# Gate matrices loaded in every second slot, and ten cache-copy pieces moved from up-projections to down-projections

## The edit

Gate matrices are loaded in slots 0, 2, 4 and 6 only, the slots whose mixer has another layer than the slot before; TensorE waits for the load of the even slot. The ten pieces 6 to 15 of the cache copy leave the up-projections of slots 4 to 7. One goes behind down 4 of each of the slots 4 to 7, and six go between the down-projections of slot 8. The waits in PIECES follow. Unchanged lines are mostly cut.

```diff
@@ -187,52 +187,52 @@
-        "kvk:0 stat:O1 kvv n1:O0 kvk:1 q:0 n1:O1 q:1 n1:O2 q:2 n1:O3 q:3 stat:O2 q:4 n2:O q:5 gw q:6 q:7 up:0 up:1 up:2 up:3 up:4 up:5 up:6 up:7 up:8 cache:6 "
-        "up:9 xr:0 up:10 kvh up:11 up:12 xr:1 up:13 up:14 up:15 up:16 up:17 up:18 xr:2 xrh:0 up:19 xrh:1 up:20 cache:7 xr:3 up:21 up:22 up:23 up:24 up:25 "
+        "kvk:0 stat:O1 kvv n1:O0 kvk:1 q:0 n1:O1 q:1 n1:O2 q:2 n1:O3 q:3 stat:O2 q:4 n2:O q:5 gw q:6 q:7 up:0 up:1 up:2 up:3 up:4 up:5 up:6 up:7 up:8 "
+        "up:9 xr:0 up:10 kvh up:11 up:12 xr:1 up:13 up:14 up:15 up:16 up:17 up:18 xr:2 xrh:0 up:19 xrh:1 up:20 xr:3 up:21 up:22 up:23 up:24 up:25 "
-        "conv:2 gate:1 lexpa:1 ats:0 down:3 xrh:3 lscan:1 cast:2 lexpm:1 xr:6 conv:3 xr:7 gate:2 ate:0 lexpa:2 cast:3 down:4 lexpm:2 ats:1 down:5 "
+        "conv:2 gate:1 lexpa:1 ats:0 down:3 xrh:3 lscan:1 cast:2 lexpm:1 xr:6 conv:3 xr:7 gate:2 ate:0 lexpa:2 cast:3 down:4 cache:6 lexpm:2 ats:1 down:5 "
-        "kvk:0 stat:O1 kvv n1:O0 kvk:1 q:0 n1:O1 q:1 n1:O2 q:2 n1:O3 q:3 stat:O2 q:4 n2:O q:5 gw q:6 q:7 up:0 up:1 up:2 up:3 up:4 up:5 up:6 up:7 up:8 cache:8 "
-        "up:9 xr:0 up:10 kvh up:11 up:12 xr:1 up:13 up:14 up:15 up:16 cache:9 up:17 up:18 xr:2 xrh:0 up:19 xrh:1 up:20 xr:3 up:21 up:22 up:23 up:24 cache:10 up:25 "
+        "kvk:0 stat:O1 kvv n1:O0 kvk:1 q:0 n1:O1 q:1 n1:O2 q:2 n1:O3 q:3 stat:O2 q:4 n2:O q:5 gw q:6 q:7 up:0 up:1 up:2 up:3 up:4 up:5 up:6 up:7 up:8 "
+        "up:9 xr:0 up:10 kvh up:11 up:12 xr:1 up:13 up:14 up:15 up:16 up:17 up:18 xr:2 xrh:0 up:19 xrh:1 up:20 xr:3 up:21 up:22 up:23 up:24 up:25 "
-        "conv:2 gate:1 lexpa:1 down:3 ats:0 xrh:3 lscan:1 cast:2 lexpm:1 xr:6 conv:3 xr:7 gate:2 ate:0 lexpa:2 cast:3 down:4  lexpm:2 ats:1 "
+        "conv:2 gate:1 lexpa:1 down:3 ats:0 xrh:3 lscan:1 cast:2 lexpm:1 xr:6 conv:3 xr:7 gate:2 ate:0 lexpa:2 cast:3 down:4 cache:7  lexpm:2 ats:1 "
-        "kvk:0 stat:O1 kvv n1:O0 kvk:1 q:0 n1:O1 q:1 n1:O2 q:2 n1:O3 q:3 stat:O2 q:4 n2:O q:5 gw q:6 q:7 up:0 up:1 up:2 up:3 up:4 up:5 up:6 up:7 up:8 cache:11 "
-        "up:9 xr:0 up:10 kvh up:11 up:12 xr:1 up:13 up:14 up:15 up:16 cache:12 up:17 up:18 xr:2 xrh:0 up:19 xrh:1 up:20 xr:3 up:21 up:22 up:23 up:24 cache:13 up:25 "
+        "kvk:0 stat:O1 kvv n1:O0 kvk:1 q:0 n1:O1 q:1 n1:O2 q:2 n1:O3 q:3 stat:O2 q:4 n2:O q:5 gw q:6 q:7 up:0 up:1 up:2 up:3 up:4 up:5 up:6 up:7 up:8 "
+        "up:9 xr:0 up:10 kvh up:11 up:12 xr:1 up:13 up:14 up:15 up:16 up:17 up:18 xr:2 xrh:0 up:19 xrh:1 up:20 xr:3 up:21 up:22 up:23 up:24 up:25 "
-        "conv:2 down:2 gate:1 lexpa:1 down:3 ats:0 xrh:3 lscan:1 cast:2 lexpm:1 xr:6 conv:3 xr:7 gate:2 ate:0 lexpa:2 cast:3 down:4 lexpm:2 ats:1 "
+        "conv:2 down:2 gate:1 lexpa:1 down:3 ats:0 xrh:3 lscan:1 cast:2 lexpm:1 xr:6 conv:3 xr:7 gate:2 ate:0 lexpa:2 cast:3 down:4 cache:8 lexpm:2 ats:1 "
-        "kvk:0 stat:O1 kvv n1:O0 kvk:1 q:0 n1:O1 q:1 n1:O2 q:2 n1:O3 q:3 stat:O2 q:4 n2:O q:5 gw q:6 q:7 up:0 up:1 up:2 up:3 up:4 up:5 up:6 up:7 up:8 cache:14 "
-        "xr:0 up:9 up:10 kvh up:11 xr:1 up:12 up:13 up:14 up:15 up:16 up:17 up:18 xrh:0 up:19 xr:2 up:20 cache:15 xr:3 up:21 up:22 up:23 up:24 up:25 up:26 "
+        "kvk:0 stat:O1 kvv n1:O0 kvk:1 q:0 n1:O1 q:1 n1:O2 q:2 n1:O3 q:3 stat:O2 q:4 n2:O q:5 gw q:6 q:7 up:0 up:1 up:2 up:3 up:4 up:5 up:6 up:7 up:8 "
+        "xr:0 up:9 up:10 kvh up:11 xr:1 up:12 up:13 up:14 up:15 up:16 up:17 up:18 xrh:0 up:19 xr:2 up:20 xr:3 up:21 up:22 up:23 up:24 up:25 up:26 "
-        "gate:1 conv:2 lexpa:1 down:3 ats:0 xrh:3 lscan:1 cast:2 lexpm:1 xr:6 conv:3 xr:7 ate:0 gate:2 lexpa:2 cast:3 down:4 ats:1 lexpm:2 down:5 "
+        "gate:1 conv:2 lexpa:1 down:3 ats:0 xrh:3 lscan:1 cast:2 lexpm:1 xr:6 conv:3 xr:7 ate:0 gate:2 lexpa:2 cast:3 down:4 cache:9 ats:1 lexpm:2 down:5 "
-        "up:17 up:18 up:19 up:20 up:21 up:22 up:23 up:24 up:25 up:26 up:27 up:28 up:29 up:30 up:31 upend down:0 down:1 down:2 down:3 down:4 down:5 "
-        "down:6 down:7 stat:D1 n1:D0 n1:D1 n1:D2 n1:D3"
+        "up:17 up:18 up:19 up:20 up:21 up:22 up:23 up:24 up:25 up:26 up:27 up:28 up:29 up:30 up:31 upend down:0 down:1 down:2 cache:10 down:3 cache:11 down:4 cache:12 cache:13 down:5 cache:14 "
+        "down:6 cache:15 down:7 stat:D1 n1:D0 n1:D1 n1:D2 n1:D3"
 PIECES = [("q", 0, 5), ("q", 0, 6), ("S", 3, 1), ("T", 0), ("q", 0, 7), ("T", 1),
-          ("u", 4, 8, 1), ("u", 4, 20, 1), ("u", 5, 8, 1), ("u", 5, 16, 1), ("u", 5, 24, 1),
-          ("u", 6, 8, 1), ("u", 6, 16, 1), ("u", 6, 24, 1), ("u", 7, 8, 1), ("u", 7, 20, 1)]
+          ("f", 4, 4), ("f", 5, 4), ("f", 6, 4), ("f", 7, 4),
+          ("f", 8, 2), ("f", 8, 3), ("f", 8, 4), ("f", 8, 4), ("f", 8, 5), ("f", 8, 6)]
@@ -768,7 +768,7 @@
         def gate(s, g):
-            pe.wait_ge(gates_in.at(s))
+            pe.wait_ge(gates_in.at(s - s % 2))
             pe.wait_ge(xcb_ok.at(s, g))
@@ -1595,7 +1595,7 @@
         def gw(s):
             p, l = mixer_of(s)
-            if s:
+            if s and mixer_of(s - 1)[1] != l:
                 if mixer_of(s - 1)[0] == 0:

```

## What the kernel has to compute

```
for l in range(DEPTH):                      # 2 layers, prompt and sample group alike
    h = rmsnorm(x)
    x_r, q, k, v, g = split(h @ w_in[l])    # 1024 -> 4608
    xc = causal_dwconv(x_r)                 # width 4
    r = sigmoid(blockdiag(xc, lru_wr[l]) + br); i = sigmoid(blockdiag(xc, lru_wi[l]) + bi)
    a = exp(-8 * r * softplus(-lam)); lru = linear_scan(a, sqrt(1 - a*a) * i * xc)
    attn = sliding_window_attention(q, k, v)          # 128 keys
    m = (sigmoid(g_A) * (lru @ w_lru_o[l]) + sigmoid(g_B) * (attn @ w_attn_o[l])) @ w_out[l]
    x = x + rmsnorm(m)
    u = causal_dwconv(rmsnorm(x) @ w_up[l])           # 1024 -> 8192, width 3
    x = x + rmsnorm((gelu(u_gate) * u_val) @ w_down[l])
# sample group: the new key and value windows are the last 128 rows of (cache, new rows)
s_win_k = concat(cache_win_k, k)[:, -128:]; s_win_v = concat(cache_win_v, v)[:, -128:]
```

## The kernel as it stood

| | before |
|---|---|
| median of 3 runs | 2645.79 us |
| profiled execution, its own time | 2647.69 us |
| its span, slowest core (core 6) | 2646.1 us |
| spans of the 8 cores | 2625.0 to 2646.1 us |
| mean granted TensorE clock | 0.979 to 0.985 |
| o_sk<-ck and o_sv<-cv, issue to landing, median | 8.1 and 8.2 us, 8 of each |
| gatesw<-gates_r, issue to landing, median | 18.1 us, 8 loads |
| wslot<-wup_r, issue to landing, median | 12.7 us, 256 loads |

### Profiler output for the unedited kernel

One profiled execution on the slowest core, in us unless ns is written; L12 is line 12 of the kernel. 1 busy time (PEld: TensorE's weight loads), 2 busy tenths in 40 slices (PEclk: granted clock), 3 DMA queues, 4 the chain that ended last, 5 costly groups with the idle time before them and its releaser, 6 DMA issues.

```text
span 2646.1 us, 46807 instructions; the slowest of 8 cores (2625.0 to 2646.1 us)
## 1 busy us (share of the span) xinstructions
PE 2477.4 (94%) x14512; PEld 1201.5 (45%) x14512; DVE 1830.5 (69%) x3262; ACT 1577.8 (60%) x2681; POOL 692.6 (26%) x1260
## 2 busy tenths in 40 slices
PE   6799999999979999999999999999999999998897
PEld 3455445444435544544444444444444444443343
DVE  5757778468774687765788477774887568883891
ACT  5845559455764554955568455784558565683551
POOL 2313641123331166212231122211222113211230
PEclk9999999999989999999999999999999999999898
DMA  9799897999969888899998999989999999989686
GB/s 200 142 169 176 141 171 149 174 165 157 166 127 180 160 145 161 148 191 193 157 175 160 180 192 162 162 169 192 169 170 171 183 184 169 161 161 183 138 157 136
DMA packets 126976, 439.59 MB, mean 166 GB/s; under 512 B 15248, under 2 KB 21776, under 8 KB 126224
## 3 DMA queue, kind: packets, MB, share of 16 engines
q0 software_dynamic: 92160, 335.59, 76.9%
q1 hardware_dynamic: 33424, 100.06, 13.1%
q10 hardware_dynamic: 1152, 0.96, 0.1%
HBM read 733.65 MB, written 46.56 MB: 295 GB/s over the span
## 4 chain that ended last, share of the span: by engine, by line
PE 66%; DMA 11%; ACT 8%; issue 6%; DVE 5%; POOL 3%; DVEq 0%; ACTq 0%; SPq 0%; POOLq 0%
PE ps L633 61%; DMA wslot<-wup_r 4%; DMA wslot<-win_r 3%; DMA xin<-xp 3%; ACT Sb L1171 2%; PE ps L649 2%; ACT L937 1%; POOL cvs L1689 1%; PE ps L777 1%; DMA xin<-xspill 1%; POOL tmps L1687 1%; DVE h L1317 1%; PE ps L827 1%; PE ps L849 1%; DMA wslot<-wdn_r 1%
## 5 line engine op out<-in xcount | busy, mean ns | idle before, releaser
L633 PE MATMUL ps<-h,wslot 128*128 128x512 bf16 x6272 | 1431.7, 382 | 43.4 <-DMA wslot<-wup_r 19.1
L633 PEld LDWEIGHTS ps<-h,wslot 128*128 128x128 bf16 x6272 | 601.7, 98 | 749.5 <-issue 79.6
L1340 DVE SCALAR_TENSOR_TENSOR cvr<-ps,smalls,cvr 128x512 f32<-128x512 f32 x1024 | 700.4, 744 | 158.1 <-ACT cvr L1053 156.7
L1053 ACT ACTIVATE cvr<-ps,smalls 128x512 f32<-128x512 f32 x512 | 395.8, 780 | 285.1 <-PE ps L633 282.2
L633 PE MATMUL ps<-A,wslot 128*128 128x512 bf16 x2048 | 462.1, 384 | 12.2 <-DVE A L1352 6.9
L633 PEld LDWEIGHTS ps<-A,wslot 128*128 128x128 bf16 x2048 | 200.5, 99 | 259.4 <-issue 33.4
L1593 POOL DMA_DIRECT2D wslot<-wup_r x256 | 139.3, 547 | 577.8 <-PE ps L633 563.6
L1290 DVE TENSOR_TENSOR mbuf<-mbuf,rstd 128x512 f32<-128x512 f32 x128 | 82.3, 683 | 143.9 <-ACT rstd L965 143.9
L1352 DVE TENSOR_TENSOR A<-cvr 128x1024 bf16<-128x1024 f32 x128 | 168.3, 1316 | 10.7 <-ACT cvr L1064 10.7
L1224 ACT ACTIVATE sgt<-ps 128x512 f32<-128x512 f32 x120 | 70.7, 595 | 146.1 <-PE ps L633 139.6
L937 ACT ACT_TABLE_LOAD x112 | 143.7, 1283 | 9.0 <-issue 7.0
(11 more groups left out here) (170 smaller groups left out, 2664.8 us busy)
## 6 DMA issues: line engine op xcount, KB each, us to landing
wslot<-wup_r POOLq DMA_DIRECT2D x256, 512.0 KB, 12.7
wslot<-win_r POOLq DMA_DIRECT2D x144, 512.0 KB, 12.4
wslot<-wdn_r POOLq DMA_DIRECT2D x128, 512.0 KB, 10.7
xspill<-mbuf SPq DMA_DIRECT2D x48, 512.0 KB, 8.6
xin<-xspill SPq DMA_DIRECT2D x48, 512.0 KB, 12.5
xin<-xp SPq DMA_DIRECT2D x32, 512.0 KB, 14.1
wslot<-wlo_r POOLq DMA_DIRECT2D x32, 512.0 KB, 7.7
wslot<-wao_r POOLq DMA_DIRECT2D x32, 512.0 KB, 10.8
```

Of the source, the lines that this page charges most:

```text
L633: r = e.matmul(out(t), lhs(k), rhs(k), start=(k == 0), stop=(k == nk - 1))
L1053: e.activation(out=cvr[:, r, vg, 0:TP], in_=t[:, :], func=AF.Identity, scale=taps(l, 2, jj), bias=tapb(l, jj)).then_inc(cv_ok.tick(s, j, v ...
L1340: x = e.scalar_tensor_tensor(out=o, in0=t[:, :], scalar=taps(l, k, jj), in1=o, op0=ALU.mult, op1=ALU.add)
```

## Timing with the edit

Run time stayed within half a per cent, down by 0.23%.

The change takes 2642.01 us (median of 10 runs; the kernel before 2646.62 us beside it), a ratio of 0.9977 with a 95% interval of 0.9968 to 0.9987: about 6 us by the ratio, 4.6 us by the medians.

A forecast was written before the change was run, and what follows sets the result against it. It took full DMA engines in the up-projections of slots 4 to 7, beside a TensorE 94% busy, as the bound. 2645.8 - 9 us recovered + 1.5 us in the last slot gave about 2638; predicted 2638.5 us, range 2629 to 2646.

The forecast's parts named there:

- Full DMA engines bound the up-projections of slots 4 to 7: Up-projections of slots 4 to 7: DMA engines as full as TensorE, shares 0.96 to 1.03, weight ring at the edge.
- 9 us come back, a third of 23.6 us of transfers: Slots 1 and 3 to 7: a third of removed transfer time returns, 7 us from weight waits, 2 us from x loads.
- Gate loads count like the pieces, 3.2 us of engine time each: Slots 1, 3, 5 and 7: each dropped 512 KB gate load frees about 3.2 us of all DMA engines.
- The last slot costs 1.5 us: Last slot: six pieces, 10.8 us of transfers after down 2, add 1.5 us; DMA share is 0.39 after 2600 us.
- The reading that the last slot has room, by its DMA share of 0.78: Last slot: DMA share 0.78 in its up-projection and 0.39 in its last downs, set against full slots 4 to 7.
- The late x loads give back 2 us: Waits ahead of the norm's statistics, 44.1 us, partly late x loads: 2 us come back from x loads behind the weights.
- The way to slower, 2655 us: Pieces at down 4 and last slot delay x loads: four norms at 1.5 us, 4 us at end; slower chance 0.06.

## Looking back

### Why the prediction was right in its total and wrong in its terms

The main cause of the measured outcome is the cache copy leaving the up-projections of slots 4 to 7, where the DMA engines were full; about half of what that gained was paid back in the last slot, where six of the pieces went. With the ten pieces left out of the kernel before, and all gate loads kept, it took 2635.07 us against 2645.22 us: the pieces cost 10.1 us where they stood (7 to 13 us by the interval). Put into the last slot, six of them lengthen it to 204.6 to 208.2 us in four traces (mean 206.5), against 201.3 to 202.2 us in the five traces of kernels with no piece there (mean 201.7), 4.8 us. The difference, 5.3 us, is near what the change gained: a ratio of 0.9977 (0.9968 to 0.9987), some 6 us, and 0.9988 (0.9967 to 1.0009), some 3 us, when run again. The forecast was 7.3 us faster, 2638.5 us; the time was 2642.01 us.

- **Full DMA engines bound the up-projections of slots 4 to 7.** Right. TensorE waited for weights in these four stretches for 13.4 and 10.6 us (mean of eight cores, two traces of the kernel before), for 2.0 and 1.9 us in the change, and for 2.8 us with the ten pieces left out. With the change, each of slots 5 to 7 takes 133.1 to 133.8 us.
- **9 us come back, a third of 23.6 us of transfers.** The size was near, and by luck. The 23.6 us were six pieces (ten leave the up-projections and four come back behind down 4) and four gate loads, 12.8 us of it the gate loads; a third of that is 7.9 us, and the forecast wrote 7 us for waits for weights and 2 us for x loads. What the runs show is made up otherwise. The ten pieces alone, about 18 us of engine time at the forecast's estimate of 1.8 us each, gave 10.1 us of kernel time when they were left out: over a half, not a third, so the step that most weights arrive in time and hide most of the load was too hopeful for a stretch whose DMA share is 1.0. The gate loads gave nothing on top that the traces show. Too small a fraction of too large a sum came out at nearly the measured size. The four up-projections shrank by 12 to 15 us in two pairs of traces, but the profiled runs overstate the change, as told at the end.
- **Gate loads count like the pieces, 3.2 us of engine time each.** Not borne out beside the move, and not settled without it. With the pieces moved and all gate loads put back, the four up-projections were as short as in the change (535.8 and 536.7 us), though slots 5 and 7 then load their gate matrices again. Slots 1 and 3, which lost a gate load and nothing else, did not get shorter in their up-projections (157.3 to 157.2 us, 156.2 to 156.9 us). With the gate loads dropped and the pieces left in place, the ratio was 0.9988 (0.9957 to 1.0018), and that trace has shorter up-projections too, 541.7 against 551.3 and 548.8 us, from another chip. So beside the move they are worth nothing that the traces show; what they would be worth without it stays open.
- **The last slot costs 1.5 us.** This was the larger miss in proportion: 4.8 us. The forecast said that the pieces start as the last weights are being fetched, and still priced them by the DMA share of 0.39 after 2600 us. The stretch just ahead of that was full before the change. These are windows of core 4 of the kernel before, in which down 2, 3 and 4 end at 2585.6, 2592.7 and 2599.8 us (length, busy us of PE, PEld, DVE, ACT and POOL, granted clock, DMA share, GB/s):

```profile
2580.00:2590.00 10.00, 9.95 (x48) 4.52 (x47) 0.00 (x0) 1.18 (x2) 1.14 (x3) 1.00 1.03 158
2590.00:2600.00 10.00, 9.95 (x47) 4.54 (x47) 0.00 (x0) 1.18 (x2) 1.05 (x2) 1.00 1.02 159
2600.00:2610.00 10.00, 9.95 (x47) 4.52 (x47) 0.00 (x0) 2.35 (x4) 0.53 (x1) 1.00 0.47 81
```

  So the first two pieces are released into full engines, and the next two at the end of down 4, as the last unit of weights goes out. In the trace of the change, on core 4, the pieces go out from 2576.0 to 2605.4 us. The five units of weights issued from then on land after 11.5 to 19.4 us, where those issued from 2534 us up to then took 6.1 to 9.5 us, and the last five units of the kernel before took 6.4 to 10.1 us. The last unit, issued at 2590.7 us, lands 17.4 us later, and the last down waits for it. Over the eight cores of that trace TensorE waits 3.1 us for weights in the last slot, 0.0 us before, and the downs behind such waits add 1.3 us at a lower granted clock: 4.4 us together (means of the cores). This is the SyncE queue of core 4 (start, length, what, count):

```profile
2576.03 7.63 SPq L1862 DMA_DIRECT2D o_sk<-ck  x2
2590.27 1.14 SPq L1862 DMA_DIRECT2D o_sv<-cv  x2
2591.50 0.73 SPq L1788 DMA_DIRECT2D xin<-xspill  x1
2597.39 8.02 SPq L1862 DMA_DIRECT2D o_sv<-cv  x2
2605.50 12.38 SPq L1788 DMA_DIRECT2D xin<-xspill  x3
```

  The late unit has two pieces issued just before it, at 2590.3 us, and an x load just behind it, at 2591.5 us, all on another queue than its own. The Trainium skill, in "DMA: Bandwidth & Descriptors", section "Queues, rings and completion order", says that each DMA engine takes turns between the queues it has work for, a packet at a time. The late landing agrees with it, but no run here tells it from another way of sharing the engines.
- **Where in the last slot the pieces go.** The reading that the last slot has room, by its DMA share of 0.78, is wrong for its up-projections as well. With the same six pieces issued there the slot stayed at 206.6 us, and the DMA share rose to 0.97 to 1.04. With the six left out it was 201.5 us. In these two places, then, the six are paid for alike.
- **The late x loads give back 2 us.** The waits ahead of the norm's statistics went from 43.6 to 42.5 us and from 42.4 to 41.3 us (mean of the cores, two pairs of traces): about 1 us, too little to show in the time.
- **The way to slower, 2655 us (its terms add up to 2655.8), by x loads held up behind the pieces on the sync queue.** The holding up came about and cost nothing at the end. On core 4 the first two closing x loads went out at 2564.8 us before, and in the change at 2591.5 and 2605.5 us. Yet from the end of the last down to the last store issued it is 14.3 us in both kernels (2629.1 to 2643.5 us on core 6 of before, 2606.4 to 2620.7 us on core 0 of the change), and the stretches with down 4 of slots 4 to 7 got no longer. The four pieces that moved there cost nothing that the traces show.

The total came out near for two reasons: the gain was put at 9 us where the pieces alone were worth 10.1 us, and the 3.3 us that were missing in the last slot fit into the range. The forecast gave 0.60 to a gain of over 0.2%; the measured 0.23%, and 0.12% when run again, lie on both sides of that line.

### What to carry to other kernels

Moving a transfer out of a full stretch gains only as far as the stretch it goes to has room: price each place by leaving the transfers out of it altogether. Here the ten pieces were worth 10.1 us where they stood, six of them cost 4.8 us in the last slot, and the four behind down 4 cost nothing that the traces show. A low DMA share averaged over a whole stretch, as the 0.78 here, or read behind the moment at which the first of the moved transfers go out, as the 0.39, was not room for them; look at the share in windows of 10 us at the very moment when the moved transfers are released, and at the slowest landing rather than the median. And a trace is one run: size a change by many runs, and use the trace to find where it acts.

### What the runs showed of the hardware that was not expected

A short wait for weights late in the kernel cost more than its length, by the clock. On core 0 of the change TensorE waits 4.3 us for weights before the last down. This is the chain that ended last there (start, length, what):

```profile
2571.12 6.92 PE ps L633 x32
...
2578.57 17.99 DMA wslot<-wdn_r
...
2596.80 9.60 PE ps L633 x32
```

And the windows around it (length, busy us of PE, PEld, DVE, ACT and POOL, granted clock, DMA share, GB/s):

```profile
2580.00:2590.00 10.00, 10.00 (x48) 4.54 (x47) 0.00 (x0) 1.18 (x2) 0.00 (x0) 1.00 1.00 170
2590.00:2596.00 6.00, 2.49 (x12) 0.93 (x10) 0.00 (x0) 1.18 (x2) 0.00 (x0) 0.92 1.23 286
2596.00:2602.00 6.00, 5.20 (x13) 1.88 (x14) 0.00 (x0) 0.00 (x0) 0.00 (x0) 0.51 0.70 112
2602.00:2608.00 6.00, 4.98 (x23) 1.95 (x21) 0.00 (x0) 1.45 (x3) 0.00 (x0) 1.00 0.14 23
```

Behind the wait the granted clock is 0.51, the 1.2 GHz level, and the down of 32 matmuls takes 9.60 us instead of 6.92. The wait and the slower down-projection make 7.0 us of the 9.5 us by which this core's last slot is longer than in the first trace of before (209.5 against 200.0 us). On core 1 of the same trace, by its timeline, a down behind a wait of 2.4 us took 8.75 us, and the one behind a wait of 1.7 us took 7.07 us, as the last downs of the kernel before do in that view. With the six pieces in the up-projections the waits were short, at most 1.2 us on core 4, and the clock stayed at 1.00 in all windows there from 2460 to 2620 us; the last slot was as long all the same, so the clock is part of how the cost appears in one placement and not its cause.

The profiled runs overstate the change. In the two pairs of traces the last store issued comes 13.1 and 9.7 us earlier in the mean of the cores, and the medians of the slowest core differ by 4.6 and 4.0 us. The choice of the run makes this, and not the mean of the cores: for the second pair, over the runs that the ratio counts, the mean span of the eight cores has a median of 2627.9 us with the change (10 runs) and of 2632.1 us before (16 runs), 4.2 us apart; the profiled run of the change had 2624.3 us and that of before 2633.8 us. In most runs the first core ends 20 to 30 us ahead of the last, and which ones are early differs from run to run: the first trace of the change has cores at 2611 and 2612 us beside others at 2634 us. Why a core is early in one run and late in the next was not tried and stays open; a pair of traces alone would have overstated the change by a factor of two.
